# Attention scores on two row halves, with a bias relative to its clipped value, in a streaming-encoder layer

### What is the reference?

```python
D_MODEL, SEQ, CHUNK, HEAD_DIM, D_FF = 1024, 2048, 64, 64, 2816
H_A, KV_A, BACK_A = 8, 2, 2          # mixer A: 8 query heads on 2 key heads, 2 chunks back
H_B, BACK_B, REL_CLIP = 8, 8, 128    # mixer B: 8 heads, 8 chunks back
...
# band_attention
s = jnp.einsum('bnqhgd,bnshd->bnhgqs', q, k_band).astype(jnp.float32) * scale
s = jnp.where(valid[None, :, None, None, None, :], s + bias[None, None], NEG_INF)
...                                  # softmax over s (with a sink in A), then p @ v
# mixer B
rel_idx = jnp.clip(band_distance(BACK_B), -REL_CLIP, REL_CLIP) + REL_CLIP
bias_b = rel_bias_b.astype(jnp.float32)[:, rel_idx][:, None]
ob = band_attention(qb, kb_band, vb_band, bias_b, band_valid(n, BACK_B), None)
```

### What does the change do?

Bias tables of mixer B hold the bias less its clipped value (`RB0`, the last entry of each head). Key tiles two and three behind then need neither bias nor mask, and get no bias matmul; the tile four behind needs a mask that is the same for all heads. Two units are issued as one pair: the even heads on rows 0 to 63, the odd heads on rows 64 to 127, each product with 64 rows and read from q directly, so the padded tiles and `pads` are gone. A pair writes two of the three score banks.

```diff
-HORDER = [0, 1, 2, 3, 4, 5, 6, 7]
+HORDER = [0, 2, 4, 6, 1, 3, 5, 7]
...
     def load_tables():
-        for i, (dst, src, key) in enumerate(((MASK, maskB_d, ("qbp", 1)),
-                                             (EB[:].rearrange("p a h q -> p (a h q)"), rbT_d, ("eb",)),
+        for i, (dst, src, key) in enumerate(((MASK[:], maskB_d, ("mask",)),
                                              (EA[:].rearrange("p a h q -> p (a h q)"), biasA_d, ("ea",)))):
             S.op('pool', (lambda e, dst=dst, src=src: e.dma_start(out=dst, in_=src)), writes=[key], dma=("tab", i))
+        dma_sp(RB0[:], rb0_d.partition_broadcast(128), [("rb0",)], ch=("c", 20))
+        dma_sp(EBF, rbT_d[0], [("ebf",)], ch=("c", 21))
...
     def table_op(ty):
+        if ty == 2:
+            S.op('dve', lambda e: e.tensor_copy(out=EB[:, 2, 0:4, :], in_=MASK[:, 384:512].unsqueeze(1).broadcast_to([128, 4, 128])),
+                 reads=[("mask",)], writes=[("ebf",), ("eb",)])
+            return
+        S.op('dve', lambda e: e.tensor_tensor(out=EBV, in0=EBV, in1=RB0[:].unsqueeze(2).broadcast_to([128, 8, 128]),
+                                              op=ALU.subtract), reads=[("rb0",), ("ebf",)], writes=[("ebf",)])
         S.op('dve', lambda e: e.scalar_tensor_tensor(
-            out=EB[:, ty, :, :], in0=EB[:, ty, :, :], scalar=8.0,
+            out=EB[:, ty, :, :], in0=EBV, scalar=8.0,
...
-            lst = [("A", kv, ko) for kv in range(2) for ko in koA] + [("B", quad, ko) for ko in koB for quad in range(2)]
+            lst = [("A", r, ko) for ko in koA for r in range(2)] + [("B", r, ko) for ko in koB for r in range(2)]
...
-        tyB = {0: 0, -1: 1, -2: 2, -3: 2, -4: 3}
+        tyB = {0: 0, -1: 1, -4: 2}
...
-        def pads(m):
...
-        def s_unit(u):
...
+        def s_pair(u):
             m, kind, a, ko, x, n = units[u]
             ka, kb, va, vb, kk = kv_src(m, ko)
+            tl = slice(m * 128, (m + 1) * 128)
+            rd, banks = s_deps(u)
+            sb_ = [SBANKS[(u + r) % 3] for r in range(2)]
+
+            def fn(e):
+                plain = kind == "B" and ko not in tyB
+                for r in range(0 if plain else 2):
+                    if kind == "A":
+                        tab = EA[:, ko + 1, r * 4:(r + 1) * 4, :]
+                    else:
+                        h0 = 0 if ko == -4 else r * 4
+                        tab = EB[:, tyB[ko], h0:h0 + 4, :]
+                    e.matmul(PS[sb_[r]][:], lhsT=IDENTB[:], rhs=tab.rearrange("p h q -> p (h q)"), start=True, stop=False)
+                if kind == "A":
+                    for r in range(2):
+                        rows = slice(r * 64, r * 64 + 64)
+                        ins = e.matmul(PS[sb_[r]][:].rearrange("p (g q) -> p g q", q=128), lhsT=ka[rows, :],
+                                       rhs=QAT[rows, :, tl], start=False, stop=True)
+                else:
+                    for j in range(4):
+                        for r in range(2):
+                            rows = slice(r * 64, r * 64 + 64)
+                            ins = e.matmul(PS[sb_[r]][:, j * 128:(j + 1) * 128], lhsT=kb(j)[rows, :],
+                                           rhs=QBT[rows, j, tl], start=plain and j == 0, stop=(j == 3))
+                return ins
+            S.op('pe', fn, reads=rd + [("ea",), ("eb",), ("identb",)], writes=banks, regions=("R2",), cost=0.34 if kind == "B" and ko not in tyB else 0.8)
+            for r in range(2):
+                pi = (u + r) % NPT
+                S.op('act', (lambda e, r=r, pi=pi: e.activation(out=PT[pi], in_=PS[sb_[r]][:], func=AF.Exp, scale=0.125)),
+                     reads=[banks[r]], writes=[("pt", pi)], regions=("R1hi",))
...
-            if u < NU and len(pend) < NPT and not blocked:
+            if u < NU and len(pend) <= NPT - 2 and not blocked:
                 def su():
-                    s_unit(u)
-                    pend.append(u)
+                    s_pair(u)
+                    pend.extend((u, u + 1))
```

More of the change, by code:

```diff
@@ L183, in build_nc @@
     sinks_d = din("sinks", [1, 8]).ap()
-    rbT_d = din("rbT", [128, 4096]).ap()
+    rbT_d = din("rbT", [2, 128, 1024]).ap()
+    rb0_d = din("rb0", [1, 8]).ap()
     ggrp_d = din("g_grp", [8, 128]).ap()
@@ L209, in build_nc @@
     EB = sb("EB", [128, 4, 8, 128], BF16)
-    QPX = sb("QPX", [128, 1024], BF16)
+    MASK = sb("MASK", [128, 512], BF16)
     XH = sb("XH", [128, 2, 1024], F32)
@@ L223, in build_nc @@
     EXPS = sb("EXPS", [128, 8], F32)
+    RB0 = sb("RB0", [128, 8], F32)
     EPSC = sb("EPSC", [128, 1], F32)
@@ L258, in build_nc @@
     PT = [R1b[:, 11264 + i * 512:11264 + (i + 1) * 512] for i in range(NPT)]
-    QAP = [R2b[:, 18512 + i * 1024:18512 + (i + 1) * 1024].rearrange("p (a g q) -> p a g q", a=2, g=4) for i in range(2)]
-    QBP = [v.rearrange("p (h q) -> p h q", q=128) for v in (R2b[:, 20560:21584], QPX[:])]
     S = Sched()
@@ L415, in setup @@
              reads=[("sink",)], writes=[("exps",)])
-    MASK = QPX[:, 0:512]
+    EBF = EB[:, 2:4, :, :].rearrange("p a h q -> p (a h q)").bitcast(F32)
+    EBV = EBF.rearrange("p (h q) -> p h q", q=128)
     def load_tables():
-        for i, (dst, src, key) in enumerate(((MASK, maskB_d, ("qbp", 1)),
-                                             (EB[:].rearrange("p a h q -> p (a h q)"), rbT_d, ("eb",)),
+        for i, (dst, src, key) in enumerate(((MASK[:], maskB_d, ("mask",)),
                                              (EA[:].rearrange("p a h q -> p (a h q)"), biasA_d, ("ea",)))):
             S.op('pool', (lambda e, dst=dst, src=src: e.dma_start(out=dst, in_=src)), writes=[key], dma=("tab", i))
+        dma_sp(RB0[:], rb0_d.partition_broadcast(128), [("rb0",)], ch=("c", 20))
+        dma_sp(EBF, rbT_d[0], [("ebf",)], ch=("c", 21))
     def table_op(ty):
+        if ty == 2:
[4 more added lines that the diff above has]
+                                              op=ALU.subtract), reads=[("rb0",), ("ebf",)], writes=[("ebf",)])
         S.op('dve', lambda e: e.scalar_tensor_tensor(
-            out=EB[:, ty, :, :], in0=EB[:, ty, :, :], scalar=8.0,
+            out=EB[:, ty, :, :], in0=EBV, scalar=8.0,
             in1=MASK[:, ty * 128:(ty + 1) * 128].unsqueeze(1).broadcast_to([128, 8, 128]),
-            op0=ALU.mult, op1=ALU.add), reads=[("qbp", 1), ("eb",)], writes=[("eb",)])
+            op0=ALU.mult, op1=ALU.add), reads=[("mask",), ("ebf",)], writes=[("eb",)])
+        if ty == 0:
+            dma_sp(EBF, rbT_d[1], [("ebf",)], ch=("c", 22))
     def ada_mm(lhs, keys, i, hh):
@@ L731, in proj_VA @@
                  reads=[ps_key(bank)], writes=[("VA", t)], regions=("R2",))
-        for v in (R2b[:, 18512:21584], QPX[:]):
-            S.op('pool', (lambda e, v=v: e.memset(v, 0.0)), writes=[("qap", 0), ("qap", 1), ("qbp", 0), ("qbp", 1)],
-                 regions=("R2",))
         S.op('pool', lambda e: e.memset(VA.rearrange("p t (h e) -> p t h e", e=65)[:, :, :, 64:65], 1.0),
@@ L853, in s_deps @@
             kk = kv_src(m, ko)[4]
-            return kk[0 if kind == "A" else 1] + [("qap" if kind == "A" else "qbp", m % 2)], [ps_key(SBANKS[u % 3])]
+            qk = [("QAT" if kind == "A" else "QBT", g, m // 4) for g in range(4)]
+            return kk[0 if kind == "A" else 1] + qk, [ps_key(SBANKS[(u + r) % 3]) for r in range(2)]
         def pv_deps(u):
@@ L858, in pv_deps, with head @@
             kk = kv_src(m, ko)[4]
-            h0 = (8 if kind == "B" else 0) + 4 * a
-            return kk[2 if kind == "A" else 3] + [("pt", u % NPT)], [ps_key(2 + i // 7) for i in (h0, h0 + 3)]
-        def s_unit(u):
+            hs = [head(kind, a, i) for i in (0, 3)]
+            return kk[2 if kind == "A" else 3] + [("pt", u % NPT)], [ps_key(2 + i // 7) for i in hs]
+        def head(kind, a, i):
+            return 4 * a + i if kind == "A" else 8 + 2 * i + a
+        def s_pair(u):
             m, kind, a, ko, x, n = units[u]
@@ L904, in pv_unit @@
             pi = u % NPT
-            slots = [oslot((8 if kind == "B" else 0) + 4 * a + i, m) for i in range(4)]
+            slots = [oslot(head(kind, a, i), m) for i in range(4)]
             def fn(e):
@@ L910, in fn @@
                     bk, c, st_ = slots[i]
-                    rhs = va[:, a * 65:(a + 1) * 65] if kind == "A" else vb[:, (4 * a + i) * 65:(4 * a + i + 1) * 65]
+                    rhs = va[:, a * 65:(a + 1) * 65] if kind == "A" else vb[:, (2 * i + a) * 65:(2 * i + a + 1) * 65]
                     ins = e.matmul(PS[bk][:, c:c + 65], lhsT=PT[pi][:, i * 128:(i + 1) * 128], rhs=rhs, start=st_,
@@ L1083, in mixer @@
             first.setdefault(un[0], x)
-        pads(0)
-        pads4 = False
         ngu = 3 * NFIRST
@@ L1095, in mixer @@
                 save_kv()
-            if not pads4 and not early and u >= first[3]:
-                pads4 = True
-                pads(4)
             if u >= NU and not pend and not late[0]:
@@ L1141, in mixer @@
             if go[1] == 2:
-                u += 1
+                u += 2
```

(13 more changed lines are left out.)

### What did one profiled run look like?

One profiled execution on the slowest core, in us unless ns is written; L12 is line 12 of the kernel. 1 busy time (PEld: TensorE's weight loads), 2 busy tenths in 40 slices (PEclk: granted clock), 3 DMA queues, 4 the chain that ended last, 5 costly groups with the idle time before them and its releaser, 6 DMA issues.

```text
span 1382.0 us, 21264 instructions; the slowest of 8 cores (1373.8 to 1382.0 us)
## 1 busy us (share of the span) xinstructions
PE 1290.0 (93%) x7661; PEld 630.5 (46%) x7661; DVE 468.7 (34%) x866; ACT 442.1 (32%) x870; POOL 191.5 (14%) x382
## 2 busy tenths in 40 slices
PE   2799999999889999999999999999988899999997
PEld 1344444554444544444444444444544454444443
DVE  2131112442543455212442111243245344521122
ACT  2241112333545542111432111233455645311110
POOL 3011001130111112001230001112011011200000
PEclk9999999999999999999999999999999999999999
DMA  9998978657134428994558656202512242899111
GB/s 179 182 191 149 171 126 130 113 86 133 17 69 103 82 51 147 171 154 135 156 151 166 118 110 105 49 1 58 96 32 36 57 70 54 155 166 169 44 47 61
DMA packets 32094, 148.21 MB, mean 107 GB/s; under 512 B 3274, under 2 KB 8567, under 8 KB 20344
## 3 DMA queue, kind: packets, MB, share of 16 engines
q0 software_dynamic: 26128, 129.64, 53.4%
q1 hardware_dynamic: 5864, 17.22, 3.5%
HBM read 258.36 MB, written 8.40 MB: 193 GB/s over the span
## 4 chain that ended last, share of the span: by engine, by line
PE 84%; DMA 5%; DVE 4%; issue 3%; ACT 2%; POOL 1%; DVEq 0%; ACTq 0%; POOLq 0%; another core or an unknown queue 0%
PE psall L660 21%; PE psall L619 17%; PE psall L622 16%; PE psall L774 9%; PE psall L695 6%; PE psall L984 4%; DMA RING<-w_gu 3%; PE psall L882 2%; PE psall L877 1%; PE psall L912 1%; PE psall L650 1%; PE psall L709 1%; DMA R<-w_ada 1%; PE psall L525 1%; DMA RING<-w_in 1%
## 5 line engine op out<-in xcount | busy, mean ns | idle before, releaser
L660 PE MATMUL psall<-R 128*128 128x512 bf16 x1320 | 288.6, 379 | 0.0
L619 PE MATMUL psall<-HT,RING 128*128 128x512 bf16 x928 | 220.9, 381 | 5.4 <-DMA RING<-w_gu 5.3
L629 DVE TENSOR_TENSOR R<-SG,psall 128x512 bf16<-128x512 f32 x136 | 93.5, 688 | 379.2 <-ACT SG L627 353.1
L622 PE MATMUL psall<-HT,RING 128*128 128x512 bf16 x928 | 219.4, 379 | 0.0
L627 ACT ACTIVATE SG<-psall 128x512 f32<-128x512 f32 x136 | 81.2, 597 | 375.1 <-PE psall L622 375.0
L660 PEld LDWEIGHTS psall<-R 128*128 128x128 bf16 x1320 | 128.3, 98 | 151.2
L774 PE MATMUL psall<-HT,RING 128*128 128x512 bf16 x640 | 147.3, 382 | 3.5 <-ACT HT L510 1.7
L619 PEld LDWEIGHTS psall<-HT,RING 128*128 128x128 bf16 x928 | 90.6, 98 | 114.6 <-issue 7.6
L622 PEld LDWEIGHTS psall<-HT,RING 128*128 128x128 bf16 x928 | 90.9, 98 | 109.9 <-issue 0.8
L569 DVE TENSOR_TENSOR XH<-psall,GG 128x1024 f32<-128x1024 f32 x48 | 58.7, 1223 | 205.2 <-ACT SG L561 183.5
L561 ACT ACTIVATE SG<-psall 128x1024 bf16<-128x1024 f32 x48 | 49.1, 1023 | 237.3 <-PE psall L660 188.5
(11 more groups left out here) (136 smaller groups left out, 1109.0 us busy)
## 6 DMA issues: line engine op xcount, KB each, us to landing
RING<-w_gu POOLq DMA_DIRECT2D x53, 1024.0 KB, 10.3
R<-w_down POOLq DMA_DIRECT2D x44, 512.0 KB, 16.9
R<-w_ada POOLq DMA_DIRECT2D x10, 1024.0 KB, 20.3
RING<-w_in POOLq DMA_DIRECT2D x10, 1024.0 KB, 9.7
RING<-w_ada POOLq DMA_DIRECT2D x8, 1024.0 KB, 9.6
out<-X SPq DMA_DIRECT2D x16, 512.0 KB, 2.6
R<-w_gu POOLq DMA_DIRECT2D x5, 1024.0 KB, 53.1
X<-x POOLq DMA_DIRECT2D x8, 512.0 KB, 26.4
```

Of the source, the lines that this page charges most:

```text
L619: e.matmul(PS[bG][:], lhsT=rb[:, k, jj * 128:(jj + 1) * 128], rhs=HT[:, k, tb * 512:(tb + 1) * 512], start=(k == 0), stop=(k == 7))
L622: ins = e.matmul(PS[bU][:], lhsT=rb[:, k, 256 + jj * 128:256 + (jj + 1) * 128], rhs=HT[:, k, tb * 512:(tb + 1) * 512], start=(k == 0), sto ...
L629: S.op('dve', (lambda e, bU=bU, sgi=sgi, j=j, tb=tb: e.tensor_tensor(out=AT[:, tb, j, :], in0=SG[:, sgi, :], in1=PS[bU][:], op=ALU.mult)), ...
L660: ins = e.matmul(PS[bk][:], lhsT=AT[:, t // 4, j, (t % 4) * 128:(t % 4 + 1) * 128], rhs=WD[:, j, hh * 512:(hh + 1) * 512], start=(j == 0), ...
```

### How long did it take before?

| what | before |
|---|---|
| time, median of 3 runs | 1387.67 us |
| the profiled execution's own time | 1383.58 us |
| its span, slowest core (core 5) | 1382.0 us |
| TensorE busy | 1290.0 us (93%) |
| ScalarE busy | 442.1 us (32%) |
| VectorE busy | 468.7 us (34%) |
| chain that ended last: TensorE, DMA, VectorE, issue, ScalarE | 84%, 5%, 4%, 3%, 2% |
| granted TensorE clock over the span | 0.992 |

### What was predicted before the run?

TensorE was taken to bound the two attention stretches, but not alone. 11.6 + 21 - 14 = 19 us less TensorE work, a third of it lost to waits, left 12 us off: 1375 us, range 1360 to 1390 us.

### Faster or slower?

Change in run time: -0.45%.

The kernel became faster by 6 us: 1381.14 us median of 7 runs, beside 1387.14 us for the kernel before; the ratio is 0.9955, with a 95% interval of 0.9944 to 0.9966. The forecast of 1375 us had the direction, and its range of 1360 to 1390 us holds the time; the gain is half of what it named. The kernel before had medians from 1384.3 to 1387.1 us over all rounds of runs, so kernels are compared here by their ratios to the kernel before that ran beside them.

What follows compares the result with a forecast made beforehand.

Steps and rivals of the forecast that it cites:

- Bias matmuls removed: Mixer B, key tiles two and three behind: 54 of 140 bias matmuls go, at 0.215 us each, 11.6 us of TensorE.
- The two row halves run together: Score products of 31 A pairs and 70 B pairs: each pair saves about 0.21 us on TensorE, 21 us.
- A change between full and half height: Every pair's switch to half-height products and back: 202 changes at 0.07 us if the array runs empty, 14 us back.
- A third of the gain: ScalarE's 202 exponentials stay and a pair needs two of three score banks: a third becomes waits, leaving 12 us.
- Pairing was to cost time: Score banks: a pair needs two of three, so TensorE waits more often; in the slower case these waits add 5 us.

### Why was the prediction right in direction, and half right in size?

The main cause of the gain, as far as the runs isolate one, is the order in which TensorE's instructions stand. The loop that builds the kernel was told 0.34 us instead of 0.8 us for a pair without bias matmuls, and made a new order. With the same instructions in the order that it makes when told 0.8 us for every pair, the kernel took as long as before the change (ratio 1.0004, 0.9992 to 1.0017); in the new order it took 0.9955 (0.9944 to 0.9966). That is 6.8 us, the whole gain. With the 54 bias matmuls put back in the order that gave 1.0004 the ratio was 1.0008: in that order neither the pairs on row halves nor the removal gain anything that can be told from noise. The prediction has no term for the order. That its direction came true is in part luck: the loop's other order gave no gain.

What in the order does it is only partly seen. On the mean core of the profiled executions the new order has 2.2 us fewer waits and 0.6 us less at the lower clock; and over all runs the slowest core lies 4.6 us above the mean one, against 6.0 us in the other order. Whether the new order would pay with the 54 matmuls still in it was not run; so it is not shown that it needs their removal.

Another way through the runs has full-height pairs: pairs alone gave 0.9972 (3.9 us gained), these without the 54 matmuls 0.9929 (6.0 us more), and the changed kernel, on row halves, 0.9955 (3.6 us lost). The sum, 6.3 us, meets the 6.2 us measured, as it must. Each part is known to about 2.5 us, and each step moved part of the order too, so these are not prices of the instructions.

In the prediction's own terms, from the one profiled execution of each kernel and as a mean over cores: it forecast 11.6 + 21 - 14 = 19 us less work and about 6 us of new waits. Measured were 32.2 us less work, 19.2 us for the changes between full and half height, so 13 us in all; 6.3 us of new waits and 1.6 us more at the lower clock leave 5.1 us, where the mean span fell by 5.3 us.

- Bias matmuls removed, 11.6 us of TensorE work: right. The trace shows 86 left of 140, and 54 times 0.216 us is 11.7 us. But TensorE work is not time here. With single units the same removal gave a ratio of 0.9999 in the old order and 1.0024 in a new one; in half-height pairs it went from 1.0008 to 1.0004 in one order. With full-height pairs, removal and new order together gave 0.0043, 6.0 us.
- The two row halves run together and save 21 us: right as work. Two half-height products start 3 or 4 ns apart, and the columns that TensorE works through are 20.6 us shorter with pairs on row halves and all bias matmuls in place.
- A change between full and half height costs 0.07 us, 14 us in all: too small. A change takes 0.095 us (two bias matmuls take 0.52 us to the next product where they took 0.43 us), and 202 of them are 19.2 us. The Trainium skill, in "TensorEngine Tiling (Array Packing)", section Key Properties, says that a change of tiling mode drains TensorE; the trace fits this, with these 0.095 us at each change. So halves and changes nearly cancel: a biased pair takes 0.85 us, as before.
- The lower clock was no term of the sum at all. In the profiled executions it cost 1.6 us more than before. Over all cores and runs, the mean granted clock was 0.995 and 0.996 in the two kernels with full-height pairs, and 0.990 and 0.993 in the same two with half-height pairs. On one core, 16 matmuls behind a half-height pair and a wait of 1.27 us took 4.86 us with the clock at 1.2 GHz for part of them; with full height, after a wait of 1.15 us, they took 3.61 us at 2.4 GHz. That half-height products bring the clock down is not shown, and two numbers speak against it: single full-height units without the 54 matmuls had a mean clock of 0.991 too, and the changed kernel's instructions in the other order kept 1.00 on all eight cores from 480 to 500 us, where that fall lies. Part of the changed kernel's 0.990 lies elsewhere: cores 4 to 7 of its profiled execution were granted 0.81, between its two levels, for 12 to 17 us each, at about 56 to 63 us, 1178 to 1183 us and, on two of them, 86 to 91 us, which no core of the other kernels' profiled executions was. Over all its runs cores 0 to 3 have 0.9915 and cores 4 to 7 have 0.9889.
- A third of the gain, 6 us, turns into waits, because exponentials stay and a pair needs two of three banks: the size was right in microseconds (6.3 us), though that is half of the 13 us saved; the reason was partly wrong. Pairing was to cost time, and pairs alone made the kernel faster by 3.9 us. An example of the waits: behind a plain pair TensorE waits for a square of 1.02 us and the exponentials. With half of each exponential left out the changed kernel gained 6.6 us, the kernel before 5.4 us, so how much of the new waiting is due to the exponentials stays open.

The step that was off is thus the price of the changes, 14 us for what measured 19.2 us: 21 less 14 us for the row halves should have been 1.4 us of TensorE work. In time the kernels with row halves took 3.6 and 5.0 us longer than those with full height, which part of the order may explain. And the order, worth 6.8 us, was put at nothing. What single units lack, that pairs have, to use the time of the bias matmuls is not settled.

### What carries over to other kernels?

Where one engine follows a fixed order that was built for the old durations, removing work from it can be worth nothing until the order is made anew, and the new order can gain or lose by itself: here it gained 6.8 us with pairs, and with single units the kernel went from 0.9999 to 1.0024. Try the removal in the old order and in a new one, and the new order without the removal, before judging it. Count a change between full-height and half-height products as a cost of its own, and ask how many products share one change: eight products of 128 columns saved 0.22 us and paid 0.19 us. With a time that the slowest of eight cores sets, look at each core's granted clock: a change can lose there what it saves in work.

### What did the runs show of the hardware that was not expected?

- A step from full-height to half-height products and one back each cost 0.095 us on TensorE, between matmuls at 2.4 GHz; products on the two row halves start 3 or 4 ns apart and run together.
- Within one execution of one program, a core with a lower granted clock can take much longer: 1372.0 us at 0.995 and 1383.7 us at 0.983. Where the clocks are close, the spans don't follow them: 1368.1 us at 0.994 and 1371.7 us at 0.995 with full-height pairs. Apart from one at the end of every core, most of the stretches at 1.2 GHz lie at the same few places of the program, in the two mixer stages, and a core has some of them and not others.
